# RG gate products made of three single-pass products with split operands, and RG units from the third on split by ScalarE and VectorE

**Profile.** The page is one execution under the profiler, slowest core; times in us unless marked ns, Lnnn a source line. Parts: engine busy times, 40 slices in busy tenths (PEclk is TensorE's granted clock), DMA queues, the critical chain, the costliest instruction groups (busy, mean ns, idle before and its releaser), DMA issues.

```text
span 490.7 us, 7833 instructions; the slowest of 8 cores (484.2 to 490.7 us)
## 1 busy us (share of the span) xinstructions
PE 460.9 (94%) x3156; PEld 429.3 (87%) x3156; DVE 318.1 (65%) x623; ACT 185.0 (38%) x313; POOL 80.9 (16%) x47
## 2 busy tenths in 40 slices
PE   1998999999999999999999999999869999999992
PEld 1996788989999999999999999998749898999892
DVE  2335628455455688757747666749997887696764
ACT  4455632340132312122132111108737547475812
POOL 2125200010110622220210300014220311300000
PEclk9999999999999999999999999999979999999997
DMA  8999559980742520220220210054301240430531
GB/s 251 296 305 320 176 208 322 295 284 13 236 135 86 172 73 15 87 78 9 87 77 10 87 44 0 2 175 139 109 31 66 75 142 1 182 113 28 197 108 45
DMA packets 19404, 62.30 MB, mean 127 GB/s; under 512 B 3624, under 2 KB 5032, under 8 KB 18856
## 3 DMA queue, kind: packets, MB, share of 16 engines
q1 hardware_dynamic: 19368, 61.80, 38.2%
HBM read 58.04 MB, written 3.76 MB: 126 GB/s over the span
## 4 chain that ended last, share of the span: by engine, by line
PE 74%; DVE 11%; DMA 7%; ACT 3%; issue 2%; SPq 2%; ACTq 0%
PE bank L530 14%; PE bank L512 14%; PE bank L513 14%; PE bank L514 14%; DMA wraw<-in_w_stream 7%; PE bank L768 4%; PE bank L737 3%; DVE r_tva L1385 2%; DVE cy L1039 2%; PE bank L586 2%; PE bank L661 1%; PE bank L727 1%; DVE xpad L1207 1%; PE bank L751 1%; DVE r_tva L1382 1%
## 5 line engine op out<-in xcount | busy, mean ns | idle before, releaser
L512 PE MATMUL bank<-xs,whi 128*128 128x344 f32 (+1 forms) x432 | 142.3, 329 | 0.0
L513 PE MATMUL bank<-xs,whi 128*128 128x344 f32 (+1 forms) x432 | 137.8, 319 | 0.0
L514 PE MATMUL bank<-xs,wlo 128*128 128x344 f32 (+1 forms) x432 | 137.5, 318 | 0.0
L512 PEld LDWEIGHTS bank<-xs,whi 128*128 128x128 f32 x432 | 81.4, 188 | 2.6 <-issue 1.0
L495 POOL TENSOR_TENSOR wlo<-wraw,whi 128x1024 fp32r<-128x1024 f32 x24 | 60.9, 2538 | 130.3 <-ACT whi L792 129.2
L513 PEld LDWEIGHTS bank<-xs,whi 128*128 128x128 f32 x432 | 81.1, 188 | 0.8 <-issue 0.2
L514 PEld LDWEIGHTS bank<-xs,wlo 128*128 128x128 f32 x432 | 81.2, 188 | 0.0
L530 PE MATMUL bank<-xo,wraw 128*128 128x132 f32 (+1 forms) x544 | 66.8, 278 | 1.2 <-DMA wraw<-in_w_stream 1.2
L530 PEld LDWEIGHTS bank<-xo,wraw 128*128 128x128 f32 x544 | 63.7, 190 | 2.7 <-DMA wraw<-in_w_stream 1.6
L493 POOL CAST whi<-wraw 128x1024 fp32r<-128x1024 f32 x14 | 17.4, 1241 | 208.0 <-DMA wraw<-in_w_stream 208.0
L811 ACT ACTIVATE xpad<-bank 128x344 f32<-128x344 f32 x36 | 16.3, 453 | 75.6 <-PE bank L514 75.6
(11 more groups left out here) (269 smaller groups left out, 723.1 us busy)
## 6 DMA issues: line engine op xcount, KB each, us to landing
wraw<-in_w_stream SPq DMA_DIRECT2D x92, 512.0 KB, 5.1
x_raw<-in_xT SPq DMA_DIRECT2D x8, 514.0 KB, 12.2
m_raw<-in_memT SPq DMA_DIRECT2D x2, 512.0 KB, 7.2
ck<-in_cache_k SPq DMA_DIRECT2D x1, 1024.0 KB, 7.0
cv<-in_cache_v SPq DMA_DIRECT2D x1, 1024.0 KB, 9.4
out_mem_kT<-kT SPq DMA_DIRECT2D x1, 1024.0 KB, 12.0
out_mem_v<-vm SPq DMA_DIRECT2D x1, 1024.0 KB, 13.7
w_rg<-in_w_rg SPq DMA_DIRECT2D x8, 128.0 KB, 4.2
```

The lines of the kernel that those rows point to most:

```text
L512: mm(out, lh, rh, start=first, stop=False, skip_group_check=skip)
L513: mm(out, lh, rl, start=False, stop=False, skip_group_check=skip)
L514: return mm(out, ll, rh, start=False, stop=last, skip_group_check=skip)
```

**Old kernel.**

| | us |
|---|---|
| time, median of 3 (lowest to highest) | 495.45 (494.81 to 498.16) |
| profiled execution, its time | 492.48 |
| its span on the slowest core | 490.7 |
| TensorE busy | 460.9 |
| VectorE busy | 318.1 |
| ScalarE busy | 185.0 |
| GpSimd busy | 80.9 |

**Computes.**

```python
def _rg_lru(u, h0, w_a, b_a, w_i, b_i, lam):          # u: the causal convolution of rg_x = x @ w_in[rg_x]
    ub = u.reshape(bsz, seqlen, RG_BLOCKS, RG_BLOCK_W)  # 8 blocks of 128 channels
    r = jax.nn.sigmoid(jnp.einsum('blki,kij->blkj', ub, w_a).reshape(bsz, seqlen, D_RG) + b_a)
    i = jax.nn.sigmoid(jnp.einsum('blki,kij->blkj', ub, w_i).reshape(bsz, seqlen, D_RG) + b_i)
    log_a = -RG_C * r * jax.nn.softplus(-lam)
    a = jnp.exp(log_a)
    bterm = jnp.sqrt(-jnp.expm1(2.0 * log_a)) * (i * u)
    ...
    _, h = lax.associative_scan(combine, (a, bterm), axis=1)
    return h, h[:, -1]
```

**Modification.** Gate products: for every tile ScalarE writes the high part of the gate weights (wg_h) and of the convolved tile (u_h, in two pieces), VectorE subtracts to get the rests (wg_l, u_l, in three pieces), and TensorE makes each gate product of three single-pass products instead of one fp32 product. New entries of the list (UH, UI, UL) say where. The buffers u_h and u_l take the place of h_out and hs_out, so the first tile's split waits for their stores. R units 2 to 7 are split by ScalarE (RH) and VectorE (RW) in place of GpSimd. The loads of the gate weights are issued at other places of the queue, and FB of tile 1 stands behind G, GS and UH of tile 2.

```diff
-        s += [("GS", 0)] if t == NT else []
+        s += [("GS", 0), ("RH", 2), ("RH", 3), ("RW", 2), ("RW", 3), ("UH", 0), ("UI", 0), ("UL", 0)] if t == NT else []
...
-    s += [("G", 1), ("GS", 1), ("RC0", 1), ("RC1", 1), ("GT", 0), ("GU", 0), ("GV", 0), ("FV", 0), ("FA", 0), ("RC2", 1),
-          ("R", 2), ("RM", 2), ("FB", 0), ("RC0", 2), ("GT", 1), ("GU", 1), ("GV", 1), ("FV", 1), ("RL", 2), ("FA", 1), ("RC1", 2),
-          ("RX", 2), ("FB", 1), ("G", 2), ("GS", 2), ("RC2", 2)]
+    s += [("G", 1), ("GS", 1), ("RC0", 1), ("RC1", 1), ("GT", 0), ("GU", 0), ("GV", 0), ("FV", 0), ("FA", 0), ("UH", 1), ("RC2", 1),
+          ("R", 2), ("RM", 2), ("UI", 1), ("UL", 1), ("FB", 0), ("RC0", 2), ("GT", 1), ("GU", 1), ("GV", 1), ("FV", 1), ("RL", 2), ("FA", 1), ("RC1", 2),
+          ("RX", 2), ("G", 2), ("GS", 2), ("UH", 2), ("FB", 1), ("RH", 4), ("RC2", 2), ("UI", 2), ("UL", 2), ("RW", 4)]
...
-            s += [("FB", i - 1), ("RX", i), ("G", i), ("GS", i), ("RC2", i)]
-    s += [("RX", 7), ("RC2", 7), ("OS", 0), ("FB", 6), ("G", 7), ...
+            s += [("FB", i - 1), ("RX", i), ("G", i), ("GS", i), ("UH", i)] + ([("RH", i + 2)] if i + 2 < NT else [])
+            s += [("RC2", i), ("UI", i), ("UL", i)] + ([("RW", i + 2)] if i + 2 < NT else [])
+    s += [("RX", 7), ("RC2", 7), ("OS", 0), ("UH", 7), ("UI", 7), ("UL", 7), ("FB", 6), ("G", 7), ...
...
-LO_BY_DVE = [n for n in SPLIT if ORDER[n][0] in ("K", "V") and (n < 4 or n % 2 == 0)]
+RG_BY_ACT_DVE = [n for n in SPLIT if ORDER[n][0] == "R" and ORDER[n][1] >= 2]
+HI_BY_ACT += RG_BY_ACT_DVE
+LO_BY_DVE = [n for n in SPLIT if ORDER[n][0] in ("K", "V") and (n < 4 or n % 2 == 0)] + RG_BY_ACT_DVE
...
 # TensorE, kinds GT, GU, GV
-                    pe.wait_ge(rg_conv, 3 * i + GATE_PARTS[kind] + 1)
-                    pe.wait_ge(wrg_in[i % 2], 16 * (i // 2 + 1))
+                    pe.wait_ge(u_lod, 3 * i + GATE_PARTS[kind] + 1)
+                    pe.wait_ge(wg_lod, i + 1)
...
-                        give(mm(o[:, 0:c1 - c0], w_rg[:, i % 2, p, :], cy[:, i % 2, c0:c1], start=True, stop=True), kind, i, p)
+                        give(split_product(o[:, 0:344], wg_h[:, p, :], wg_l[:, p, :], u_h[:, c0 - K1:c0 - K1 + 344],
+                                           u_l[:, c0 - K1:c0 - K1 + 344], True, True), kind, i, p)
...
 # ScalarE
+                if kind == "UH":
+                    if i == 0:
+                        act.wait_ge(h_stored, 32)
+                        act.wait_ge(*emptied("BC", 3, 0))
+                    else:
+                        act.wait_ge(*filled("GV", i - 1, 1))
+                    act.wait_ge(wrg_in[i % 2], 16 * (i // 2 + 1))
+                    fn(wg_h[:], w_rg[:, i % 2], ACT.Copy).then_inc(wg_hid, 1)
+                    act.wait_ge(rg_conv, 3 * i + 2)
+                    fn(u_h[:, 0:688], cy[:, i % 2, K1:691], ACT.Copy).then_inc(u_hid, 1)
+                elif kind == "UI":
+                    act.wait_ge(rg_conv, 3 * i + 3)
+                    fn(u_h[:, 688:UW - 1], cy[:, i % 2, 691:PADW], ACT.Copy).then_inc(u_hid, 1)
+                elif kind == "RH":
+                    n = UNITS_OF["R", i]
+                    act.wait_ge(*unit_landed(n))
+                    hi_free(act, n)
+                    fn(hi_of(n), wraw[:, n % SLOTS, :], ACT.Copy).then_inc(hi_done, 1)
...
 # VectorE
+                if kind == "RW":
+                    lo_unit(UNITS_OF["R", i])
+                elif kind == "UL":
+                    dve.wait_ge(wg_hid, i + 1)
...
+                    tt(wg_l[:], w_rg[:, i % 2], wg_h[:].bitcast(F32), ALU.subtract).then_inc(wg_lod, 1)
+                    for part, (c0, c1) in enumerate(GATE_THIRDS):
+                        dve.wait_ge(u_hid, 2 * i + (1 if part < 2 else 2))
+                        dve.wait_ge(rg_conv, 3 * i + part + 1)
+                        u = slice(c0 - K1, c1 - K1)
+                        tt(u_l[:, u], cy[:, i % 2, c0:c1], u_h[:, u].bitcast(F32), ALU.subtract).then_inc(u_lod, 1)
```

More of the change, by code:

```diff
@@ L116, in make_schedule @@
             s += [("RMS", 1), ("RMN", 1)] if i == 4 else []
-            s += [("FB", i - 1), ("RX", i), ("G", i), ("GS", i), ("RC2", i)]
-    s += [("RX", 7), ("RC2", 7), ("OS", 0), ("FB", 6), ("G", 7), ("GS", 7), ("GT", 7), ("GU", 7), ("GV", 7), ("FV", 7), ("OS", 1),
+            s += [("FB", i - 1), ("RX", i), ("G", i), ("GS", i), ("UH", i)] + ([("RH", i + 2)] if i + 2 < NT else [])
+            s += [("RC2", i), ("UI", i), ("UL", i)] + ([("RW", i + 2)] if i + 2 < NT else [])
+    s += [("RX", 7), ("RC2", 7), ("OS", 0), ("UH", 7), ("UI", 7), ("UL", 7), ("FB", 6), ("G", 7), ("GS", 7), ("GT", 7), ("GU", 7), ("GV", 7), ("FV", 7), ("OS", 1),
           ("OR", 6), ("FA", 7), ("OS", 2), ("OS", 3), ("FB", 7), ("OS", 4), ("OS", 5), ("OS", 6), ("OS", 7), ("OR", 7), ("LN", 0)]
@@ L124 @@
 WINDOW = dict(P=0, PM=1, PL=2, R=0, RM=1, RL=2)
+UW = PADW - K1 + 1
 GATE_PARTS = dict(GT=0, GU=1, GV=2)
@@ L261, in hybrid_step @@
         w_rg = sb(b, "w_rg", [P, 2, 2, P])
+        wg_h, wg_l = sb(b, "wg_h", [P, 2, P], F32R), sb(b, "wg_l", [P, 2, P], F32R)
         with ExitStack() as c:
@@ L265, in hybrid_step @@
         h0 = sb(b, "h0", [P, D])
+        with ExitStack() as c:
+            u_h, u_l = sb(c, "u_h", [P, UW], F32R), sb(c, "u_l", [P, UW], F32R)
         h_out, hs_out = sb(b, "h_out", [P, D]), sb(b, "hs_out", [P, D])
+        mask = sb(b, "mask", [P, P])
         h_in = sb(b, "h_in", [P, 2, P])
@@ L278, in hybrid_step @@
         d_sd = sb(b, "d_sd", [NH, NH, DS])
-        mask, smask = sb(b, "mask", [P, P]), sb(b, "smask", [DS, DS])
+        smask = sb(b, "smask", [DS, DS])
         ac2 = sb(b, "ac2", [48, OT], F32R)
@@ L314, in hybrid_step @@
         const_set, d_zeroed = sem("const_set"), sem("d_zeroed")
-        stored, y_stored = sem("stored"), sem("y_stored")
+        stored, h_stored, y_stored = sem("stored"), sem("h_stored"), sem("y_stored")
+        u_hid, u_lod, wg_hid, wg_lod = sem("u_hid"), sem("u_lod"), sem("wg_hid"), sem("wg_lod")
         act_step, dve_step = sem("act_step"), sem("dve_step")
@@ L458, in _ @@
                     sp.wait_ge(*emptied("ST", NT - 1, 0))
-                    store(O["h_prompt"], h_out[:])
-                    store(O["h_sample"], hs_out[:])
+                    sp.dma_start(O["h_prompt"], h_out[:]).then_inc(h_stored, 16)
+                    sp.dma_start(O["h_sample"], hs_out[:]).then_inc(h_stored, 16)
                     sp.wait_ge(silu_done, NT + NG)
@@ L463, in _ @@
                     store(O["ssd_edge"], c_edge[:])
-                if kind == "G" and i >= 2:
-                    load_gates(i)
+                if kind == "R" and i >= 3:
+                    load_gates(i - 1)
+                if (kind, i) == ("OS", 0):
+                    load_gates(NT - 1)
             sp.wait_ge(last_set, NT)
@@ L471, in _ @@
                 sp.dma_start(O["y"][:, 4 * h:4 * h + 4, :], res[:, 4 * h:4 * h + 4, :]).then_inc(y_stored, 16)
-            sp.wait_ge(stored, 16 * 7)
+            sp.wait_ge(stored, 16 * 5)
+            sp.wait_ge(h_stored, 32)
             sp.wait_ge(y_stored, 32)
@@ L786, in hi_units @@
             def hi_units(upto):
-                while made[0] < len(HI_BY_ACT) and HI_BY_ACT[made[0]] <= upto:
+                while made[0] < len(HI_BY_ACT) and HI_BY_ACT[made[0]] <= upto and HI_BY_ACT[made[0]] not in RG_BY_ACT_DVE:
                     n = HI_BY_ACT[made[0]]
@@ L831, in _ @@
                         fn(xh[:, k, :], x_raw[:, k, 1, :], ACT.Copy).then_inc(x_hid, 1)
-                if kind == "K":
+                if kind == "UH":
[16 more added lines that the diff above has]
+                    fn(hi_of(n), wraw[:, n % SLOTS, :], ACT.Copy).then_inc(hi_done, 1)
+                elif kind == "K":
                     from_bank(kT[:, i, :], slice(0, NM), "K", i, 0)
@@ L1003, in lo_units @@
             def lo_units(upto):
-                while lows[0] < len(LO_BY_DVE) and LO_BY_DVE[lows[0]] <= upto:
+                while lows[0] < len(LO_BY_DVE) and LO_BY_DVE[lows[0]] <= upto and LO_BY_DVE[lows[0]] not in RG_BY_ACT_DVE:
                     lo_unit(LO_BY_DVE[lows[0]])
@@ L1058, in _ @@
                         tt(xl[:, k, :], x_raw[:, k, 1, :], xh[:, k, :].bitcast(F32), ALU.subtract).then_inc(x_lod, 1)
-                if kind == "K":
+                if kind == "RW":
+                    lo_unit(UNITS_OF["R", i])
+                elif kind == "UL":
+                    dve.wait_ge(wg_hid, i + 1)
+                    if i == 0:
+                        own.did(nc.vector.memset(u_h[:, UW - 1:UW].bitcast(F32), 0.0))
+                        own.did(nc.vector.memset(u_l[:, UW - 1:UW].bitcast(F32), 0.0))
+                    tt(wg_l[:], w_rg[:, i % 2], wg_h[:].bitcast(F32), ALU.subtract).then_inc(wg_lod, 1)
[4 more added lines that the diff above has]
+                        tt(u_l[:, u], cy[:, i % 2, c0:c1], u_h[:, u].bitcast(F32), ALU.subtract).then_inc(u_lod, 1)
+                elif kind == "K":
                     if i == NT - 1:
```

**Outcome.** The kernel now needs 3.2% more time.

The changed kernel takes 511.28 us (median of 4; 509.05 to 511.94) against 495.13 us for the kernel before, a ratio of 1.0325 (95% interval 1.0281 to 1.0369). It is slower by 16 us. The forecast was 493.5 us in a range up to 502.

The account below looks back on a forecast made before the run. From the first gate product on, TensorE and VectorE were taken to bound the kernel in turn. 4.8 us saved, less 2 us at the start and about 1 us later, left some 2 us off 495.45: 493.5 us, range 486 to 502.

Parts of the forecast that it names:

- TensorE saves 4.8 us: Gate products: 0.58 us each as fp32, 0.48 us as three single-pass products; over 48 products 4.8 us of TensorE saved.
- the prediction's own rule: Gates, per tile: about 1 us lost where VectorE holds the tile up, 0.6 us gained where TensorE does.
- With GpSimd silent VectorE is no longer held up, some 1.8 us per tile: Three-column copy before the convolution: without GpSimd splitting units, VectorE loses one hold-up of about 1.8 us less per tile.
- VectorE takes over 1.4 us and 1.7 us a tile: VectorE's added work per tile: 1.4 us for a unit's low half, about 1.7 us for convolved tile and weights.
- The first gates come 2 us later, as VectorE's idle 6.91 us hide the splits of two units: First tile: two just-landing units are split first, 5.1 us each; VectorE's 6.91 us idle hides most, leaving 2 us delay.
- About 1 us is lost for each tile that VectorE holds up: Gates of each tile held by VectorE: the split's first third now stands behind the whole convolution, losing about 1 us.
- The strongest other way, VectorE's chain longer in every tile and 4 us at the start, about 505 us: Seven tiles lose 1 us each, the start 4 us with a lower clock: about 505 us; slower by over 1%: 0.22.

**Why the prediction was wrong.**

The main cause of the loss is that the split makes ScalarE, and through it the gates, wait for the convolution. With the split's instructions all in place on ScalarE and VectorE, but fp32 gate products that read none of their results, the kernel took 508.3 us, 2.84% more than before; with the same instructions copying data that was long there, 494.6 us, 0.45% more. These 2.4%, some 12 us, are the wait of the split's copies for the convolution, in a list where the square root and the tanh of the gates stand behind them. They include what the lower clock behind TensorE's pauses cost: the mean granted clock of the two dies was 0.978 and 0.976 with the wait and 0.987 without it. In ratios to the kernel before, with 1% taken as 4.95 us:

| step | ratio (95% interval) | step in us |
|---|---|---|
| units split by ScalarE and VectorE, gate-weight loads and FB of tile 1 at their new places, gates unsplit | 0.9927 (0.9903 to 0.9951) | -3.6 |
| + the gate split's instructions on data that is there; nothing reads their results | 1.0045 (1.0028 to 1.0062) | +5.8 |
| + the same on the convolved tile, still unread | 1.0284 (1.0243 to 1.0324) | +11.8 |
| + TensorE waits for the split | 1.0376 (1.0323 to 1.0430) | +4.6 |
| + three products in place of the fp32 one: the change | 1.0325 (1.0281 to 1.0369) | -2.5 |

The fourth step's intervals touch, but its two kernels ran side by side, at 508.13 to 509.13 and 512.36 to 514.30 us, so its sign is shown; in it ScalarE's copies also wait for the gate products of the tile before. The last step's intervals overlap: its sign is likely, not shown. The second step is not work alone: on core 0, where it comes to 9.4 us, 5.7 of them arise at the first gates, and there ScalarE could start on the first of the two units 2.9 us later than without these instructions, as the unit landed later.

Point by point:

- *TensorE saves 4.8 us.* The price was nearly right: a gate product is three starts 0.16 us apart, and the six of a tile took 3.1 us where nothing held them, against 3.6 before. The Trainium skill ("FP8 and Floating Point Precision", TensorE Precision Notes) says that a true fp32 product is four passes; here it cost 0.58 us, and four times 0.16 us are 0.64, so the trace agrees within a tenth. But the sum books it for all eight tiles, though by the prediction's own rule only a tile that TensorE holds up gains its 0.6 us. Little of it reached the end (2.5 us by the last step above, whose sign is not shown), since the products moved behind waits, and after the pauses they ran 0.29 us apart. TensorE's busy time rose from 460.9 to 463.4 us.
- *With GpSimd silent VectorE is no longer held up, some 1.8 us per tile.* Right: the copy of three columns, up to 2.32 us before, took 0.17 us at most after. With the gates split and the units left to GpSimd the kernel took 521.8 us, some 10 us more than with both changed. With the units moved and the gates unsplit it took 490.5 us against 493.7, but that kernel also has FB of tile 1 behind GS of tile 2, and a pause of 4.83 us that TensorE made for GS is gone there; how much of the gain is GpSimd's silence is open.
- *VectorE takes over 1.4 us and 1.7 us a tile.* Right in size: 1.23 us, and 0.42 + 1.37 = 1.8 us. What the gate split's instructions cost on both engines together, on data that is there, is the 5.8 us of the second step.
- *The first gates come 2 us later, as VectorE's idle 6.91 us hide the splits of two units.* Mis-sized: 7.5 us on core 0. On the slowest core the units' landings let ScalarE go on at 330.1 and 334.2 us, after that idle time, which had ended at 328.5 us before, and the first tile's split waited behind both. With these two units' splits moved behind it the kernel took 506.5 us, 4 to 5 us less.
- *About 1 us is lost for each tile that VectorE holds up.* This is the step that failed, with about 1 us in the sum for all that follows the first gates. It counted what VectorE does ahead of a gate, and put ScalarE's new copies at nothing without a reason. But ScalarE's list was given a copy that waits for the last third's convolution, ahead of the tanh that frees the gates' banks. The wait cost 11.8 us in the kernel whose split is unread. In the changed kernel 2.7 us were lost at tile 1, 3.6 at tile 2 and 2.2 at tile 7. The Trainium skill ("TensorE: Matmul & The Clock Gate", Architectural detail) says that ScalarE and VectorE take their instructions strictly first in, first out; the trace agrees: with the split unread, ScalarE was idle for 5.95 us at one copy while the tanh of three finished products stood behind it.
- *The strongest other way, VectorE's chain longer in every tile and 4 us at the start, about 505 us.* The side was right, and the start with its lower clock came (7.5 us). The chain through VectorE alone did not: on core 0 nothing was lost at tile 3 and 1.0 us from there to tile 6, and the largest part of the loss hung on ScalarE's wait. The range ended at 502 us, too low for it even so.

My own first theory behind the result, that the split's place in VectorE's list was all, fell too: with two thirds split ahead of the last convolution the kernel took 513.8 us, with the last third moved behind the second third's gates as well 517.8 us, and with the splits of units 2 and 3 also behind the first tile's 512.7 us. In the lists that were tried the wait went from ScalarE to VectorE and back. Whether a list exists that hides it was not settled, and so what the wait costs in the changed kernel itself, where TensorE needs the split, is not shown apart.

**What to carry to other kernels.**

An instruction that a change puts on an engine with idle time costs more than its duration if it waits: everything behind it in that engine's list waits too. So ask of each added instruction what it waits for and what stands behind it, before adding up busy times. And to tell work from wait, let the added instructions run on data that is already there: here that one run took 494.6 us where the same instructions, waiting for the convolution, took 508.3.

**What the runs showed of the hardware.**

- GpSimd held VectorE up for the length of its instruction: with the units left to GpSimd, a copy of three columns that began 0.39 us behind GpSimd's subtraction of a unit (2.38 us) took 2.02 us and ended with it; without it the copy took 0.16 us. In the kernel before, five of the last six units held a VectorE instruction up so on core 2, which then took 2.0 to 2.5 us. The Trainium skill ("GPSIMD Engine Reference", Key points) says that the two share their SBUF interfaces, with contention for VectorE's two-port modes or two SBUF inputs; the trace agrees that the two contend; which of the conditions this copy, with its one input, met it does not show.
- TensorE's clock after a pause: behind the 5.04 us pause of the first gates the products of 344 columns followed each other at 0.29 us, the rate of 1.2 GHz, and not at 0.16 us, that of 2.4 GHz. The granted clock of that stretch was 0.56, and six gate products took 5.1 us in it; with the pause taken away it was 1.00 and they took 3.1 us. The mean granted clock fell from 0.994 to 0.975 on both dies.
